# Four input tiles loaded and multiplied between the first modulation blocks, the residual's turns moved between the second norm's shift units, and the sample's last steps split over three engines

## What was changed

The loads of the first four input tiles go between the fourth and the fifth modulation block, and their products are spread over the modulation blocks, each as soon as its block of the input is there. The residual's turns go between the shift units of the second norm (prompt, ahead of units 5 and 7) and behind them (sample), and ScalarE's copies of them behind its share of the second norm. VectorE takes the products of the short convolution earlier among its taps. At the end GpSimd takes the first product with the final gain and the first three quarters of the sample's row; ScalarE copies the gate for it and squares these quarters; the last quarter stays on VectorE, its square included; the spreads of the gate use other banks.

```diff
 EARLY_FF = 3
+EARLY_IN = 4
+MODS_FIRST = 4
 EARLY_OUT = 4
 G1_BEFORE_MEAN, G1_BEFORE_VAR = 3, 5
+TURNS_BEFORE_SHIFT = {5: range(0, KD // 2), 7: range(KD // 2, KD)}
...
 FIRST_TAPS, SECOND_TAPS = 9, 6
-TAPS_BEFORE_GC = [25, 38, 48]
+TAPS_BEFORE_GC = [14, 24, 34]
+
+
+EARLY_PRODUCTS = {MODS_FIRST - 1: [(0, 0), (1, 0), (0, 1), (1, 1), (0, 2), (1, 2), (0, 3), (1, 3), (2, 0), (3, 0), (2, 1), (3, 1)],
+                  MODS_FIRST: [(2, 2), (3, 2), (2, 3), (3, 3)]}
+EARLY_PRODUCTS.update({b: [(n, b - 1) for n in range(EARLY_IN)] for b in range(MODS_FIRST + 1, KD + 1)})
...
-GROUPS = pairs(FIRST_MODS) + pairs([("in", _n, 0) for _n in range(len(IN_TILES))] + MIDDLE)
+MOD_PAIRS = pairs(FIRST_MODS)
+GROUPS = MOD_PAIRS[:MODS_FIRST] + pairs([("in", _n, 0) for _n in range(EARLY_IN)]) + MOD_PAIRS[MODS_FIRST:]
+GROUPS += pairs([("in", _n, 0) for _n in range(EARLY_IN, len(IN_TILES))] + MIDDLE)
 GROUPS += [(("ff1", 0, 0),), (("ff1", 1, 0),), (("ff2", 0, 0), ("ff1", 2, 0))]
...
         ys_sb = sb("ys_sb", [P, QCOLS])
+        sample_gate = ln_x[:].rearrange("p k n -> p (k n)")[:, 0:QCOLS]
         new = sb("new", [P, NEW_N])
...
         GATE_ROWS_BANKS = (ADA_BANK, 5)
-        GATE_BANKS = (3, 4, 0, 1, 3)
+        GATE_BANKS = (3, 4, 3, 4, 3)
         FGB_BANK = 2
...
         XS_BANK = 2
+        WIDE_ROWS, LAST_ROWS = slice(0, P - C_ROWS), slice(P - C_ROWS, P)
...
                                  ).then_inc(h2_sample_ready, 1)
+
+            gp.wait_ge(x2_ready, 2)
+            gp.wait_ge(final_copied, 1)
+            nc.gpsimd.tensor_mul(y_sb[:, 0:D // 2], x2[:, 0:D // 2], fgb[:, 0:D // 2]).then_inc(x2_scaled, 1)
+            gp.wait_ge(sample_copied, 1)
+            gp.wait_ge(sample_gate_copied, 1)
+            done = step(nc.gpsimd.tensor_mul(x2s[WIDE_ROWS, :], x2s[WIDE_ROWS, :], sample_gate[WIDE_ROWS, :]))
+            gp.wait_ge(gp_step, done)
+            nc.gpsimd.tensor_add(x2s[WIDE_ROWS, :], x2s[WIDE_ROWS, :], xs_q[WIDE_ROWS, :]).then_inc(sample_wide_ready, 1)
...
-            act.wait_ge(x1_turned, 1)
-            nc.scalar.copy(x1t[:].rearrange("p (h n) -> p h n", h=2), banks[:, X1T_BANK:X1T_BANK + 2, :])
-            nc.scalar.copy(xs_q[:], banks[:, XS_BANK, 0:QCOLS]).then_inc(x1_copied, 1)
             copy_rows(ROWS_AT[("part", SC2)])
...
                                      scale=gain2[:, b, 0:1], bias=mod(SH2)[:, b, 0:1]).then_inc(h2_odd_ready, 1)
+
+            act.wait_ge(x1_turned, 1)
+            nc.scalar.copy(x1t[:].rearrange("p (h n) -> p h n", h=2), banks[:, X1T_BANK:X1T_BANK + 2, :])
+            nc.scalar.copy(xs_q[:], banks[:, XS_BANK, 0:QCOLS]).then_inc(x1_copied, 1)
...
-            def add_partial(dst, at, before):
+            def add_partial(at, before):
                 act.wait_ge(x2_squared, at + 1)
-                nc.scalar.activation(tail[:, dst:dst + 1], ssq[:, at:at + 1], ACT.Identity, scale=1.0 / D, bias=before
+                nc.scalar.activation(tail[:, at:at + 1], ssq[:, at:at + 1], ACT.Identity, scale=1.0 / D, bias=before
                                      ).then_inc(partial_ready, 1)
-
+                act.wait_ge(partial_ready, at + 1)
...
             square_columns(slice(0, D // 2), 2, 0)
-            add_partial(5, 0, eps[:, 0:1])
+            add_partial(0, eps[:, 0:1])
+            act.wait_ge(sample_gate_spread, 1)
+            nc.scalar.copy(sample_gate[WIDE_ROWS, :], banks[WIDE_ROWS, SIDE_BANK, 0:QCOLS]).then_inc(sample_gate_copied, 1)
             square_columns(slice(D // 2, 3 * QCOLS), 3, 1)
-            act.wait_ge(partial_ready, 1)
-            add_partial(0, 1, tail[:, 5:6])
+            add_partial(1, tail[:, 0:1])
+            act.wait_ge(sample_wide_ready, 1)
+            nc.scalar.activation(sample_junk[WIDE_ROWS, :], x2s[WIDE_ROWS, :], ACT.Square, accum_out=ssq[WIDE_ROWS, 5:6]
+                                 ).then_inc(sample_squared, 1)
             square_columns(slice(3 * QCOLS, D), GATE_BLOCKS, 2)
             act.wait_ge(x2_squared, 3)
-            act.wait_ge(partial_ready, 2)
-            nc.scalar.activation(tail[:, 1:2], ssq[:, 2:3], ACT.Sqrt, bias=tail[:, 0:1], scale=1.0 / D
+            nc.scalar.activation(tail[:, 4:5], ssq[:, 2:3], ACT.Sqrt, bias=tail[:, 1:2], scale=1.0 / D
                                  ).then_inc(last_root, 1)
-            act.wait_ge(sample_ready, 1)
-            nc.scalar.activation(sample_junk, x2s[:], ACT.Square, accum_out=ssq[:, 5:6]
-                                 ).then_inc(sample_squared, 1)
             act.wait_ge(last_rstd, 1)
             act.wait_ge(x2_scaled, 1)
-            nc.scalar.activation(y_sb[:, 0:D // 2], y_sb[:, 0:D // 2], ACT.Identity, scale=tail[:, 2:3]
+            nc.scalar.activation(y_sb[:, 0:D // 2], y_sb[:, 0:D // 2], ACT.Identity, scale=tail[:, 6:7]
                                  ).then_inc(out_ready[0], 1)
             act.wait_ge(sample_total, 1)
-            nc.scalar.activation(tail[:, 3:4], banks[:, SIDE_BANK, 511:512], ACT.Sqrt, bias=eps[:, 0:1], scale=1.0 / D
+            nc.scalar.activation(tail[:, 5:6], banks[:, SIDE_BANK, 511:512], ACT.Sqrt, bias=eps[:, 0:1], scale=1.0 / D
                                  ).then_inc(sample_root, 1)
...
-            times_gate = {}
-
             def times(j):
...
                 v.wait_ge(acc_copied, 1 + cs.start // (D // 2))
-                times_gate[j] = step(nc.vector.tensor_mul(x2[:, cs], x2[:, cs],
-                                                          banks[:, GATE_BANKS[j], 0:cs.stop - cs.start]))
+                nc.vector.tensor_mul(x2[:, cs], x2[:, cs], banks[:, GATE_BANKS[j], 0:cs.stop - cs.start]
+                                     ).then_inc(gate_used, 1)
...
                 cs = gate_cols(j)
-                v.wait_ge(v_step, times_gate[j])
+                v.wait_ge(gate_used, j + 1)
                 nc.vector.tensor_add(x2[:, cs], x2[:, cs], x1t[:, cs]).then_inc(x2_ready, 1)
...
             add_gate_rows(2)
-            v.wait_ge(x2_ready, 2)
-            nc.vector.tensor_mul(y_sb[:, 0:D // 2], x2[:, 0:D // 2], fgb[:, 0:D // 2]).then_inc(x2_scaled, 1)
             times(2)
...
             v.wait_ge(sample_copied, 1)
-            v.wait_ge(sample_gate_spread, 1)
-            done = step(nc.vector.tensor_mul(x2s[:], x2s[:], banks[:, SIDE_BANK, 0:QCOLS]))
+            v.wait_ge(sample_gate_spread, 2)
+            done = step(nc.vector.tensor_mul(x2s[LAST_ROWS, :], x2s[LAST_ROWS, :], banks[LAST_ROWS, SIDE_BANK, 0:QCOLS]))
             v.wait_ge(v_step, done)
-            nc.vector.tensor_add(x2s[:], x2s[:], xs_q[:]).then_inc(sample_ready, 1)
+            done = step(nc.vector.tensor_add(x2s[LAST_ROWS, :], x2s[LAST_ROWS, :], xs_q[LAST_ROWS, :]))
+            v.wait_ge(v_step, done)
+            nc.vector.scalar_tensor_tensor(sample_junk[LAST_ROWS, :], x2s[LAST_ROWS, :], 1.0, x2s[LAST_ROWS, :],
+                                           ALU.mult, ALU.mult, accum_out=ssq[LAST_ROWS, 5:6]
+                                           ).then_inc(sample_squared, 1)
             v.wait_ge(last_root, 1)
-            nc.vector.reciprocal(tail[:, 2:3], tail[:, 1:2]).then_inc(last_rstd, 1)
+            nc.vector.reciprocal(tail[:, 6:7], tail[:, 4:5]).then_inc(last_rstd, 1)
             v.wait_ge(last_rstd, 1)
             v.wait_ge(x2_ready, GATE_BLOCKS)
-            nc.vector.scalar_tensor_tensor(y_sb[:, D // 2:D], x2[:, D // 2:D], tail[:, 2:3], fgb[:, D // 2:D],
+            nc.vector.scalar_tensor_tensor(y_sb[:, D // 2:D], x2[:, D // 2:D], tail[:, 6:7], fgb[:, D // 2:D],
                                            ALU.mult, ALU.mult).then_inc(out_ready[1], 1)
             v.wait_ge(sample_root, 1)
-            nc.vector.reciprocal(tail[:, 4:5], tail[:, 3:4]).then_inc(sample_rstd, 1)
+            nc.vector.reciprocal(tail[:, 7:8], tail[:, 5:6]).then_inc(sample_rstd, 1)
             v.wait_ge(sample_rstd, 1)
-            v.wait_ge(sample_ready, 1)
-            nc.vector.scalar_tensor_tensor(ys_sb[:], x2s[:], tail[:, 4:5], final_rows, ALU.mult, ALU.mult
+            v.wait_ge(sample_wide_ready, 1)
+            nc.vector.scalar_tensor_tensor(ys_sb[:], x2s[:], tail[:, 7:8], final_rows, ALU.mult, ALU.mult
                                            ).then_inc(sample_out_ready, 1)
...
                 products(("in", n, 0), lambda k: hf[:, k, first:COLS], ks)
+
+            def early_products(b):
+                for n, k in EARLY_PRODUCTS.get(b, []):
+                    pe.wait_ge(h_ready, k + 1)
+                    if n == FGB_BANK and k == 0:
+                        pe.wait_ge(final_copied, 1)
+                    in_products(n, [k])
...
                     last.then_inc(final_spread, 1)
-                if b:
-                    turn_block(b - 1)
-            turn_block(KD - 1)
-            for k in range(KD):
-                pe.wait_ge(h_ready, k + 1)
-                in_products(0, [k])
-            for n in range(1, len(IN_TILES)):
-                if n == FGB_BANK:
-                    pe.wait_ge(final_copied, 1)
```

(59 more changed lines are left out.)

## The computation

```python
def trunk(x, c, ...):                       # DEPTH = 1, D = 1024, all float32
    c_act = jax.nn.silu(c)
    mod = (c_act @ w_ada[l] + b_ada[l])[:, None, :]
    sh1, sc1, g1, sh2, sc2, g2 = jnp.split(mod, 6, axis=-1)
    h = rmsnorm(x, norm1_g[l]) * (1 + sc1) + sh1
    y, bp, bs, bc = mixer(h, ...)
    x = x + g1 * y
    h = rmsnorm(x, norm2_g[l]) * (1 + sc2) + sh2
    x = x + g2 * (jnp.square(jax.nn.relu(h @ w_ff1[l])) @ w_ff2[l])
    return rmsnorm(x, final_g), ...

def mixer(h, ...):
    z = h @ w_in                            # 1024 x 2176
    u, gb, gc, v, ga, gg = jnp.split(z, IN_SPLITS, axis=-1)
    ya = pool_mix(u_ext, ...)
    yb = gb * causal_dwconv(cv_ext, sconv_w)            # cv = gc * v, width 3
    dc = causal_dwconv(gl_ext, conf_w) + conf_b         # gl = ga * sigmoid(gg), width 31
    yc = jax.nn.silu(layernorm(dc, conf_ln_g, conf_ln_b))
    return jnp.concatenate([ya, yb, yc], axis=-1) @ w_out, ...
```

## The kernel as it stood

| | |
|---|---|
| time, median of 3 runs | 236.21 us (235.75 to 236.32) |
| profiled execution, span of the slowest core | 235.0 us (cores 232.9 to 235.0) |
| TensorE matmul busy | 208.4 us, 89% |
| VectorE, ScalarE, GpSimd busy | 143.5, 96.8, 17.7 us |
| DMA | 73.78 MB, mean 314 GB/s |
| chain of waits | PE 79%, DMA 10%, issue 3%, DVE 3%, ACT 2% |

### One profiled run, no edit

One profiled execution on the slowest core, in us unless ns is written; L12 is line 12 of the kernel. 1 busy time (PEld: TensorE's weight loads), 2 busy tenths in 40 slices (PEclk: granted clock), 3 DMA queues, 4 the chain that ended last, 5 costly groups with the idle time before them and its releaser, 6 DMA issues.

```text
span 235.0 us, 5257 instructions; the slowest of 8 cores (232.9 to 235.0 us)
## 1 busy us (share of the span) xinstructions
PE 208.4 (89%) x1692; PEld 180.6 (77%) x1692; DVE 143.5 (61%) x298; ACT 96.8 (41%) x227; POOL 17.7 (8%) x45
## 2 busy tenths in 40 slices
PE   0297398999999999998699999999999999999880
PEld 0275256999999859995499999999889899998440
DVE  0117124089999234332246788887888888889874
ACT  0449240003100244222355665555565555567133
POOL 7500000000662000000000000000000000000000
PEclk9999855699999999999979999999999999999998
DMA  5999999999999999999999999999999999999602
GB/s 161 273 326 332 339 350 347 318 350 333 335 351 342 342 336 282 336 336 338 346 343 356 326 342 339 333 349 339 343 310 308 339 340 342 351 346 349 236 1 95
DMA packets 11115, 73.78 MB, mean 314 GB/s; under 512 B 1472, under 2 KB 1616, under 8 KB 2640
## 3 DMA queue, kind: packets, MB, share of 16 engines
q1 hardware_dynamic: 10832, 73.40, 93.0%
q0 software_dynamic: 256, 0.04, 0.1%
HBM read 72.77 MB, written 0.67 MB: 312 GB/s over the span
## 4 chain that ended last, share of the span: by engine, by line
PE 79%; DMA 10%; issue 3%; DVE 3%; ACT 2%; SPq 2%; ACTq 0%; DVEq 0%
PE banks L1036 46%; PE banks L1178 18%; DMA raw<-w_stream 10%; PE banks L1008 4%; PE banks L986 2%; PE banks L998 2%; SPq L446 1%; PE banks L1058 1%; PE banks L1196 1%; PE banks L1096 1%; PE banks L1211 1%; PE banks L1137 1%; PE banks L1023 1%; DVE wlo L893 1%; DVE gate_rows L914 0%
## 5 line engine op out<-in xcount | busy, mean ns | idle before, releaser
L1036 PEld LDWEIGHTS banks<-hf,raw 128*128 128x128 f32 x784 | 99.6, 198 | 3.9 <-issue 1.4
L1036 PE MATMUL banks<-hf,raw 128*128 128x129 f32 (+3 forms) x784 | 100.1, 286 | 1.2 <-DVE hf L880 1.2
L893 DVE TENSOR_TENSOR wlo<-raw,whi 128x1024 fp32r<-128x1024 f32 x32 | 39.2, 1225 | 16.7 <-ACT whi L648 16.7
L901 DVE SCALAR_TENSOR_TENSOR acc_s<-raw,hidf,acc_s 128x1024 f32<-128x1024 f32 x31 | 39.6, 1279 | 0.0
L1178 PE MATMUL banks<-whi,hid 128*128 128x512 f32 x128 | 37.4, 414 | 0.0
L648 ACT CAST whi<-raw 128x1024 fp32r<-128x1024 f32 x32 | 33.2, 1041 | 0.0
L796 DVE SCALAR_TENSOR_TENSOR dc<-gl_ext,head,dc 128x128 f32<-128x128 f32 x78 | 23.9, 372 | 0.8
L1178 PEld LDWEIGHTS banks<-whi,hid 128*128 128x128 f32 x128 | 21.7, 189 | 3.2 <-issue 0.4
L628 ACT ACTIVATE relu<-banks 128x129 f32<-128x129 f32 x32 | 9.0, 281 | 31.5 <-PE banks L1036 31.4
L1178 PE MATMUL banks<-wlo,hid 128*128 128x512 f32 x64 | 20.1, 395 | 0.7 <-DVE wlo L893 0.7
L986 PE MATMUL banks<-raw,cact 128*32 128x256 f32 x128 | 10.9, 477 | 5.2 <-DMA raw<-w_stream 5.2
(11 more groups left out here) (147 smaller groups left out, 154.5 us busy)
## 6 DMA issues: line engine op xcount, KB each, us to landing
raw<-w_stream SPq DMA_DIRECT2D x66, 1024.0 KB, 26.7
raw<-w_stream SPq DMA_DIRECT2D x5, 512.0 KB, 16.7
head<-head_in SPq DMA_DIRECT2D x1, 880.0 KB, 6.2
y_out<-sq SPq DMA_DIRECT2D x2, 256.0 KB, 2.2
qrows<-q_in POOLq DMA_DIRECT2D x8, 5.0 KB, 8.1
new_out<-new SPq DMA_DIRECT2D x1, 126.0 KB, 22.5
ys_out<-ys_sb SPq DMA_DIRECT2D x1, 16.0 KB, 2.0
```

Source lines behind the costliest of these rows:

```text
L893: nc.vector.tensor_sub(wlo[:, s, :], slot(("ff2", f, 0)), whi[:, s, :].bitcast(F32)).then_inc(lo_ready, 1)
L901: nc.vector.scalar_tensor_tensor(acc_s[:], slot(unit), weight, acc_s[:], ALU.mult, ALU.add).then_inc(w2_read, 1)
L1036: last = nc.tensor.matmul(banks[:, bank_of(tile), 0:src.shape[-1]], slot(unit)[:, k * P:(k + 1) * P], src, start=(k == 0), stop=(k == KD - ...
```

## A guess before measuring

The weight stream bounds the kernel until about 29 us, then TensorE is busy without a break; 2.0 + 1.5 - 1.2 = 2.3 us less than 236.2 gives 234.0 us, range 231.4 to 237.0.

## Timing with the edit

New time over old: 1.0635, so slower.

The changed kernel takes 251.62 us (median of 6 runs, 250.3 to 267.84) against 236.23 us (235.75 to 238.17): slower, ratio 1.0635 with a 95% interval of 1.0571 to 1.0699.

The account below looks back on a forecast made before the run.

Parts of the forecast that it names:

- the feed-forward part runs at TensorE's own pace and carries the gain to the end: From the feed-forward part on, TensorE sets the pace, so the time gained earlier is kept to the end.
- a gain of up to 4.5 us: Input phase: dense products begin at 29 us, the clock comes back some 9 us earlier, worth up to 4.5 us.
- a loss of 1.2 us: Second norm's scale and shift units: 1.2 us lost to catching up with the weight stream and a longer low clock afterwards.
- the slower side is a clock held low in the mixed stretch, 237.5 us: Modulation blocks with products between them end after 50 us, tiles 1.5 us later than before: 237.5 us; slower 0.14.
- the input tiles end 2 us earlier: Input phase: products begin earlier, but the last block lands about 6 us later with ten tiles following; net 2 us earlier.
- 3.5 us gained by then: Before the scale units: 2.0 us from the input tiles and 1.5 us from moving the residual's turns.
- the last steps cost nothing net: End of kernel: ScalarE loses a 0.42 us square, TensorE gets three spreads earlier, VectorE gets a square; no net gain.

## Afterwards

### Why the prediction was wrong

The forecast was 234.0 us and faster; the kernel takes 251.6 us. The main cause: on pairs of cores the granted clock goes to 0.81, in the traced execution from 119 us to the end of the feed-forward part, and a step of that part takes 3.71 us there instead of 3.17. The whole part takes 118.7 us on such a core and took 105.1 us before. Of the 32 slow cores in six executions, 28 had the spans that go with such a fall. The metric is the slowest core, so one pair is enough. The fall depends on the data that TensorE multiplies: with zeros in the two normed inputs and the same schedule of instructions, no core of 80 had it, and the kernel took 239.8 us where the one before, on the same chip and in its executions without slow pairs, took about 238.4. The changed kernel with real data was not run beside that one; it had slow pairs in all of its own six executions.

**That the feed-forward part runs at TensorE's own pace and carries the gain to the end.** This is the step that failed. The prediction knew two levels of the clock, counted fewer microseconds at 0.50 as a gain of up to 4.5 us, and, but for a share in a loss of 1.2 us, put what the clock does behind the second norm at nothing. The runs showed a third level in its place. The stretch at 0.50 from 28 to 45 us did go (it came between 16 and 26 us, for 3 to 7 us). But with the turns put back and only the early input tiles and the new last steps kept, ten of twelve executions had pairs of slow cores and took 255.6 to 256.9 us; in the one that was traced they were at 0.81 from 33 and 50 us, for 159 to 160 us. And the turns among the shift units kept TensorE's clock at 1.00 into the feed-forward part on seven of eight cores, where all had been at 0.50 for some 3 us before. Those turns alone, in the old kernel, made it 250.4 us in four executions of four, against 236.5 us with slow pairs in 4 of 19 executions for the old kernel on that chip. Eight products without use at the same place made 28 of 40 cores slow, against 14 of 56 without them, though the median time there was no longer with them (252.6 us against 256.6).

**That the slower side is a clock held low in the mixed stretch, 237.5 us.** The stretch of modulation blocks with products between them was at 1.00 from 26 us on. The rival was of the right kind, the clock, at the wrong place and level, and 14 us too small.

**That the input tiles end 2 us earlier.** Right, and 1 us too small: the wide taps behind the fourteenth tile start 2.9 us earlier (mean of eight cores 69.0 to 66.1 us).

**That of 3.5 us gained by then only 1.2 us are lost at the second norm.** Mis-sized. The scale units of the second norm began 4.3 us earlier, and 3.7 us of that were lost. The scale and shift units are 8 MB; once TensorE came to them earlier it waited, on one core 1.4 and 1.5 us, for shift units, and the feed-forward part began 0.6 us earlier (114.4 to 113.8 us), not 2.3. The queue was at a share of about 1.00 before and after; TensorE had merely been close behind it. Where a stage takes the stream's time, another order on TensorE gains nothing. Part of the 1.2 us was meant for a longer low clock; the low clock at the start of the feed-forward part went instead, which made the part 0.6 to 1.4 us shorter on cores 0 to 4.

**That the last steps cost nothing net.** Wrong by 1.14 us, from the last products of the feed-forward part to the sample's last product (11.42 to 12.56 us on one core). Three spreads ahead of the last gate units put them back by about 0.4 us. VectorE's share of the sample, cut from 128 to 32 partitions, still takes 0.42 us an operation and has one more; and an addition beside GpSimd's product takes 0.77 us instead of 0.41.

So without 0.81 the gains and losses cancel, to the same time or slightly more: ratio 1.0043 (1.0011 to 1.0075) with zeros, and 1.0031 (0.9985 to 1.0076) with the turns put back, in the executions without slow pairs.

**What stays open.** Which pairs fall in an execution, and what of the approach decides it. That a start at 0.50 protects was my theory after the run with only the turns moved, and it fell: with an idle gap of 7.3 us ahead of the feed-forward part it began at 0.50, came to 1.00 at 125 us and fell to 0.81 at 131 us, and 14 of 32 cores were slow. A start at full clock does not suffice either: five cores of the changed kernel's trace began the part at 1.00 and stayed there. That the cores reach dense products at full clock at nearly the same time was not tried. In the run with only the turns moved all eight began them within 1.1 us and all fell; in the old kernel the clock came back on the eight over 2.8 us and none fell; in the changed kernel seven began them at full clock over 2.2 us and two fell. The chips differ too: the unchanged kernel had slow pairs in 0 of 6, 4 of 19, 5 of 7 and 4 of 13 executions on four occasions, so the change made likelier what the old kernel also does. The comparison of each part with the whole was not made on one chip.

### What to carry to other kernels

Look at the spans and clocks of all cores before the page of one: two cores at 0.88 beside six at 0.98 point to the clock at once, and it is no instruction of the slowest core's page. On all eight cores work that fills a lighter stretch ahead of dense matmuls can cost more than it saves, so it is to be timed over many executions, with the old kernel beside it on the same chip and the slow cores counted, and a repeat with zeroed operands separates the clock from the schedule. A lighter stretch put in on purpose is not shown to help: the idle gap of 7.3 us did not. Before counting a gain on TensorE, follow it to the next stage that reads weights faster than the stream brings them, and see whether TensorE stood close behind its loads there.

### What the runs showed of the hardware

- A third level of the granted clock, 0.81, that comes in pairs of cores (0 and 1, 2 and 3, 4 and 5, 6 and 7) and not by die: 6 and 7 in one trace, with 4 and 5 of the same die at 1.00; 0, 1, 4 and 5 in another. By the spans (above 245 us), in no execution of any kernel here did one core of a pair fall without the other.
- In the feed-forward part it came 4 to 7 us after the dense products had begun at full clock: 113.9 and 118.9 us on core 6 of the changed kernel, 125 and 131 us on core 0 with the gap.
- It let go by itself with TensorE busy, after 159 to 160 us (33 to 191 us, 50 to 210 us on two pairs of one execution with the turns put back).
- It did not come in ten executions with zeros as the moving data of the input and feed-forward products, though four of the eight traced cores began the dense part at full clock.
- VectorE's operation over 256 columns takes 0.42 us on 32 partitions and 0.41 us on 128.
